# Input and gate norms on VectorE instead of ScalarE, in a one-layer hybrid decoder on eight cores

## What was changed

For every position the norm of x, (x - mean) * rstd, and the norm of gelu(v) are now one two-operation instruction each on VectorE, reading mean and rstd, where ScalarE computed scale * x + bias from rstd and -mean * rstd. GpSimd no longer computes -mean * rstd for these two. Of the eight turned blocks of x ScalarE now evacuates six and VectorE two (four and four for the samples). In ScalarE's list gelu of v and the copy of turned q and k now stand ahead of the closing norm of p-2. The output type and shape of everything are as before.

```diff
+def first_half(p):
+
+    return 4 if p == SMP else 6
...
         def tb(p, c):
 
-            if p == 0:
-                return bankbf(4 if c < 4 else 7)[:, (c % 4) * 128:(c % 4 + 1) * 128]
-            return bankbf(5 if c < 4 else 0)[:, (c % 4) * 128:(c % 4 + 1) * 128]
+            n, i = (0, c) if c < first_half(p) else (1, c - first_half(p))
+            return bankbf(((5, 0) if p else (4, 7))[n])[:, i * 128:(i + 1) * 128]
...
             def terms_x(p):
...
-                norm_terms(rstd2, nmr2, mv2, s_rsx)
+                inverse_std(rstd2, mv2).then_inc(s_rsx, 1)
...
             def terms_gv(p):
...
-                norm_terms(rstdg, nmrg, mvg, s_rsg)
+                inverse_std(rstdg, mvg).then_inc(s_rsg, 1)
...
             def transpose_x(p, half):
...
-                for c in range(4 * half, 4 * half + 4):
+                for c in range(first_half(p), 8) if half else range(first_half(p)):
...
         def act_program(e):
-            def norm_x(p):
-                e.wait_ge(s_rsx, p + 1)
-                if p:
-                    e.wait_ge(s_xT, p)
-                e.activation(out=xn, in_=xb(p), func=AF.Identity, bias=nmr2[:, 0:1], scale=rstd2[:, 0:1]).then_inc(s_xn, 1)
...
             def evac_x(p):
...
-                for c in range(4):
+                for c in range(first_half(p)):
...
-            def norm_gv(p):
-                e.wait_ge(s_rsg, p)
-                e.activation(out=gvf, in_=gvf, func=AF.Identity, bias=nmrg[:, 0:1], scale=rstdg[:, 0:1]).then_inc(s_gn, 1)
...
-            norm_x(0)
-            norm_x(1)
             evac_x(0)
...
-                if p + 1 < NPOS:
-                    norm_x(p + 1)
...
-                if mixed(p - 2) and early and p - 1 != SMP:
-                    norm_close(p - 2)
                 if early:
                     gelu_v(p)
                 if p - 1 == SMP:
                     copy_values_t()
                 if early:
                     copy_qk_t(p)
-                if p - 1 == SMP:
+                if mixed(p - 2) and early:
                     norm_close(p - 2)
...
                 if early:
-                    norm_gv(p)
                     table(AF.Exp, 1)
...
         def dve_program(e):
...
             def stats_x(p):
...
-                    e.wait_ge(s_rsx, p)
+                    e.wait_ge(s_xn, p)
...
+            def norm_x(p):
+
+                e.wait_ge(s_rsx, p + 1)
+                if p:
+                    e.wait_ge(s_xT, p)
+                e.tensor_scalar(out=xn, in0=xb(p), scalar1=mv2[:, 0:1], scalar2=rstd2[:, 0:1],
+                                op0=ALU.subtract, op1=ALU.mult).then_inc(s_xn, 1)
+
+            def norm_gv(p):
+
+                e.wait_ge(s_rsg, p)
+                e.tensor_scalar(out=gvf, in0=gvf, scalar1=mvg[:, 0:1], scalar2=rstdg[:, 0:1],
+                                op0=ALU.subtract, op1=ALU.mult).then_inc(s_gn, 1)
...
             def evac_x(p):
...
-                    for c in range(4, 8):
+                    for c in range(first_half(p), 8):
...
             def gate_stats(p):
...
-                    e.wait_ge(s_rsg, m - 1)
+                    e.wait_ge(s_gn, m - 1)
...
+            norm_x(0)
             stats_x(1)
             ada(2)
+            norm_x(1)
             ada(3)
...
+                if p + 1 < NPOS:
+                    norm_x(p + 1)
                 if early:
                     gate_stats(p)
...
                 if p + 1 < NPOS:
                     evac_x(p + 1)
+                if early:
+                    norm_gv(p)
                 if p + 2 < NPOS and p + 1 != SMP:
                     stats_x(p + 2)
```

More of the change, by code:

```diff
@@ L218, in build_nc @@
         rstd2 = sb("rstd2", [128, 1], F32)
-        nmr2 = sb("nmr2", [128, 1], F32)
         stg = sb("stg", [128, 12], F32)
@@ L222, in build_nc @@
         rstdg = sb("rstdg", [128, 1], F32)
-        nmrg = sb("nmrg", [128, 1], F32)
         st3 = sb("st3", [128, 12], F32)
```

## The computation

```python
def _project(h, w_in, pos, sgu_g, sgu_b):       # h = LN0(x) * (1 + scale1) + shift1
    z = h @ w_in
    q, k, v, zu, zv = jnp.split(z, [...], axis=-1)
    q = _rotary(q, pos); k = _rotary(k, pos)
    u = jax.nn.gelu(zu)
    gv = _layer_norm(jax.nn.gelu(zv), sgu_g, sgu_b)
    return q, k, v, u, gv

mix = jnp.concatenate([_attn_prompt(q, k, v, sinks), u * (tril(w_s) @ gv + b_s)], -1) @ w_o
x = LN1(ALPHA * x + gate1 * mix)
x = LN2(ALPHA * x + gate2 * _ffn(LN0(x) * (1 + scale2) + shift2))   # SwiGLU, D_FF 2816
```

## The kernel as it stood

| | |
|---|---|
| time, median of 3 runs (lowest to highest) | 857.14 us (855.41 to 858.77) |
| profiled execution, its own time beside its span | slowest core 860.7 us; the eight cores span 850.2 to 860.7 us |
| PE busy over the span | 775.9 us (90%) |
| DVE busy | 429.0 us (50%) |
| ACT busy | 336.0 us (39%) |
| POOL busy | 257.8 us (30%) |
| chain that ended last | PE 68%, DMA 10%, issue 7%, POOL 6%, DVE 6%, ACT 3% |

### One profiled run, no edit

The page is one execution under the profiler, slowest core; times in us unless marked ns, Lnnn a source line. Parts: engine busy times, 40 slices in busy tenths (PEclk is TensorE's granted clock), DMA queues, the critical chain, the costliest instruction groups (busy, mean ns, idle before and its releaser), DMA issues.

```text
span 860.7 us, 15519 instructions; the slowest of 8 cores (850.2 to 860.7 us)
## 1 busy us (share of the span) xinstructions
PE 775.9 (90%) x5227; PEld 436.1 (51%) x5227; DVE 429.0 (50%) x910; ACT 336.0 (39%) x582; POOL 257.8 (30%) x352
## 2 busy tenths in 40 slices
PE   0287989898999898999999999999999999999995
PEld 0233445454555454555546654665466546654872
DVE  2322377757776677524265427532753175316416
ACT  2135658978887878423102300340023102210210
POOL 1404257858776766630010001000100010001001
PEclk9997999989999899999999999999999999999998
DMA  9999969991239992799332002300230013002201
GB/s 148 151 172 187 151 82 193 192 193 54 90 113 180 185 210 82 163 220 186 70 119 101 2 1 106 115 2 1 90 132 2 1 74 123 1 1 74 75 2 49
DMA packets 48887, 87.98 MB, mean 102 GB/s; under 512 B 9493, under 2 KB 29941, under 8 KB 48778
## 3 DMA queue, kind: packets, MB, share of 16 engines
q0 software_dynamic: 33904, 37.62, 31.1%
q1 hardware_dynamic: 14906, 49.37, 17.6%
HBM read 106.25 MB, written 20.32 MB: 147 GB/s over the span
## 4 chain that ended last, share of the span: by engine, by line
PE 68%; DMA 10%; issue 7%; POOL 6%; DVE 6%; ACT 3%; DVEq 0%; SPq 0%; POOLq 0%; ACTq 0%
PE ps L984 18%; PE ps L957 16%; PE ps L961 16%; PE ps L759 7%; PE ps L922 4%; DMA RX<-w_up 3%; DMA W<-w_in 3%; PE ps L729 2%; DMA expsink<-sinks 2%; DMA RX<-xp 1%; POOL RX L594 1%; DMA x1d<-RX 1%; POOL rstd L556 1%; PE ps L844 1%; POOL RH L606 1%
## 5 line engine op out<-in xcount | busy, mean ns | idle before, releaser
L1231 ACT ACTIVATE sg<-ps 128x384 f32<-128x384 f32 (+1 forms) x132 | 62.0, 471 | 332.1 <-PE ps L957 332.1
L1508 DVE TENSOR_TENSOR RH<-sg,ps 128x384 bf16<-128x384 f32 (+1 forms) x132 | 70.0, 531 | 175.2 <-PE ps L961 133.6
L984 PE MATMUL ps<-W,RH 128*128 128x512 bf16 x704 | 152.9, 379 | 0.0
L759 PE MATMUL ps<-W,RH 128*128 128x512 bf16 (+1 forms) x552 | 121.1, 370 | 5.7 <-POOL RH L625 1.5
L984 PEld LDWEIGHTS ps<-W,RH 128*128 128x128 bf16 x704 | 68.8, 98 | 82.4
L554 POOL TENSOR_SCALAR rsP<-mvP 128x1 f32<-128x1 f32 x17 | 13.6, 797 | 294.0 <-DVE mvP L1317 287.6
L957 PE MATMUL ps<-RH,RX 128*128 128x384 bf16 (+1 forms) x528 | 92.8, 319 | 2.2 <-DMA RX<-w_up 1.7
L961 PE MATMUL ps<-RH,RX 128*128 128x384 bf16 (+1 forms) x528 | 92.7, 319 | 0.0
L957 PE MATMUL ps<-RH,WA 128*128 128x384 bf16 (+1 forms) x528 | 91.9, 317 | 0.1
L961 PE MATMUL ps<-RH,WA 128*128 128x384 bf16 (+1 forms) x528 | 91.9, 317 | 0.0
L759 PEld LDWEIGHTS ps<-W,RH 128*128 128x128 bf16 x552 | 53.9, 102 | 60.2 <-issue 17.9
(11 more groups left out here) (176 smaller groups left out, 984.3 us busy)
## 6 DMA issues: line engine op xcount, KB each, us to landing
RX<-w_ada POOLq DMA_DIRECT2D x12, 1024.0 KB, 24.8
RR<-x1d SPq DMA_DIRECT2D x24, 512.0 KB, 3.9
x1d<-RX SPq DMA_DIRECT2D x17, 512.0 KB, 6.0
yp<-RR SPq DMA_DIRECT2D x15, 512.0 KB, 2.7
RX<-xp SPq DMA_DIRECT2D x12, 512.0 KB, 6.5
xa<-x1d SPq DMA_DIRECT2D x10, 512.0 KB, 5.5
W<-w_down POOLq DMA_DIRECT2D x2, 2048.0 KB, 29.2
WA<-w_gate POOLq DMA_DIRECT2D x1, 2816.0 KB, 29.7
```

What stands on the lines that cost most here:

```text
L759: ins = e.matmul(out=out[:, 0:w], lhsT=hT[:, k, :], rhs=w_in_sb[:, k, c0:c0 + w], start=(k == 0), stop=(k == 7))
L984: ins = e.matmul(out=bank(b + half), lhsT=hidT[:, f, t * 128:(t + 1) * 128], rhs=wd_sb[:, f, half * 512:(half + 1) * 512], start=(f == 0), ...
L1231: e.activation(out=sg[:, (f % 2) * 384:(f % 2) * 384 + N], in_=bank(2 * (f % 2))[:, 0:N], func=AF.Silu).then_inc(s_si, 1)
L1508: e.tensor_tensor(out=hidT[:, f, 0:N], in0=sg[:, (f % 2) * 384:(f % 2) * 384 + N], in1=bank(2 * (f % 2) + 1)[:, 0:N], op=ALU.mult).then_in ...
```

## Forecast, written ahead of the run

TensorE, busy 64.8 of 70 us in the mixer stage, left about 1 us in a 14.9 us step. Up to 0.5 us lost against about 0.4 us saved a step gave +1 us over 16 steps: 858 us, range 846 to 868.

## Measured

The kernel now needs 2.5% more time.

The changed kernel takes 879.07 us (median of 4 runs, 878.04 to 880.65) where the kernel before took 857.73 us (855.41 to 858.77). The ratio is 1.0251, 95% interval 1.0227 to 1.0275: slower by 21.3 us. Forecast were 858 us and a range of 846 to 868 us. Medians here and in the experiments are over all executions; the ratios and their intervals leave out those in which the cores of a whole die were granted a lower TensorE clock and took longer.

A forecast was written before the change was run, and what follows sets the result against it.

The forecast's parts named there:

- at most 1.4 us and 0.7 us by its 0.69 us for 512 f32 columns: What both norms, of x and of v, were to add to VectorE in a mixer step; 0.5 us of evacuation leaves it.
- waits for GpSimd: Norm of v on VectorE: GpSimd first finishes a 2.35 us gain product, then 1.1 us of terms; statistics and close stand behind.
- I estimate the close 1 us later, with 0.5 us of slack in front of the rotation, so up to 0.5 us a step lost: VectorE's list in the mixer: norm of v delays the close and then the rotation, up to 0.5 us a step lost.
- The sum itself: Up to 0.5 us lost against about 0.4 us saved a step, put at +1 us over 16 steps.
- The strongest way to the other side: VectorE's list becomes the loop of each step, 0.7 us longer over 16 steps, 868 us; slower by over 0.5% had 0.37.
- About 0.4 us a step that gelu of v, coming 1.5 us sooner, saves before the turning of x: ScalarE's new order in the mixer: earlier gelu of v was to save about 0.4 us a step.
- The norm of x falls into waits that it has: On VectorE the norm of x was to fit into existing waits, 1.4 us before its evacuation of x.
- come at most 0.2 to 0.3 us sooner: ScalarE's exponentials, table load and copy of q, k, v: 0.8 us goes and 0.75 us comes between turned blocks and exponentials.

## Looking back

### Why the prediction was wrong

The kernel took 879.1 us where 857.7 us were measured before and 858 us forecast. The main cause of the 21.3 us is a wait between VectorE and GpSimd. VectorE's one-instruction norm of v (gelu of v, 512 columns) took 2.14 us in the mean instead of 0.54 us. In GpSimd's list a 2.35 us bias addition stands right behind the small term that this norm waits for, so it starts 0.14 us before the norm, and the norm is held up until it ends. When that addition was made to wait for the norm, and nothing else was changed, the norm took 0.54 us and the kernel 868.4 instead of 879.1 us. That is 10.7 us, half of the loss. TensorE's pause before q and k are turned, 12.9 to 16.5 us a core before and 28.7 to 30.7 us after, was 15.4 to 16.6 us in that run on the six cores at full clock. The second cause is ScalarE's new order, 7.7 us when it alone was changed in the kernel before.

Point by point:

- **The norms cost "at most 1.4 us and 0.7 us by its 0.69 us for 512 f32 columns", and the norm of v "waits for GpSimd".** This is the step that failed, by the term of 0.7 us. The prediction saw that the norm waits for the terms that GpSimd computes, and took it that the two engines then work side by side; the bias addition that follows those terms in GpSimd's list is not in it. Its size was taken from other VectorE instructions on 512 f32 columns, 0.69 us. Alone, the instruction is even faster, 0.54 us, and the norm of x on 1,024 columns takes 0.80 us where 1.4 us were allowed for. But these two are held up by GpSimd: the norm of v took about 2.49 us where a 2.35 us GpSimd addition had begun 0.14 us before, as in most of the 17 steps, and 0.54 us where GpSimd was idle. VectorE's statistics of v, on the same 512 f32 columns, took 0.69 us with such a GpSimd instruction under way or not, so the 0.69 us came from instructions that did not wait here. The Trainium skill, in "SBUF — State Buffer", section "Who interferes with whom", says that a VectorE instruction in a two-port mode and a GpSimd instruction exclude each other for the whole instruction, and that whichever is issued first goes first; it counts the operation used here among those that can enter such a mode. By that rule the trace agrees: the wait lasts to the end of GpSimd's instruction and not for a share of it (where the addition had begun 1.57 us before the norm, the norm took 1.06 us). No run here put the same instruction at one-port speed, so that the mode is what makes it wait is cited and not shown.

- **"I estimate the close 1 us later, with 0.5 us of slack in front of the rotation, so up to 0.5 us a step lost".** The chain was the right one, mis-sized. With the wait, VectorE's list sets the step: TensorE's pause before turning q and k went from 12.9 to 30.4 us, and plain steps (4 to 6) grew from a mean of 14.7 to 16.7 us. With the wait gone these steps are 14.9 us. (The sum itself, 0.5 less 0.4 us over 16 steps, is 1.6 us and not 1.) The strongest way to the other side, VectorE's list as the loop at 0.7 us a step and 868 us, was the right mechanism; it left out the collision, and so gave 11 us where 21 were measured. That the kernel without the collision takes 868.4 us does not bear it out: VectorE's list no longer sets its plain steps.

- **"About 0.4 us a step that gelu of v, coming 1.5 us sooner, saves before the turning of x".** Wrong in sign. ScalarE's new order alone, in the kernel before, costs 7.7 us (865.8 against 858.2, ratio 1.0109). The closing norm comes later, so GpSimd's gain product does, and the terms of v behind it: the norm of v then waits 9.7 us for them instead of 0.6 us (8.8 to 10.2 us over the eight cores). That chain is read from the trace; the cost of the order is measured. The forecast's 1.5 us sooner for gelu of v counted what the order frees and not what it delays. A clear gain stands in one step only. In step 14 the kernel before waited 1.65 us for gelu of v and soon after ran the output projection at a granted clock of 0.50, the lower level of 1.2 GHz; that step takes 19.9 us before and, with the order changed and no such stretch in it on any core, 16.6 us. The kernel before in step 14:

```profile
core 4: us, PE busy (x) PEld busy (x) DVE busy (x) ACT busy (x) POOL busy (x), PEclk, DMA share, GB/s
298.00:301.40 3.40, 3.40 (x10) 1.20 (x9) 0.48 (x2) 3.37 (x7) 3.19 (x3) 0.50 1.05 145
```

```profile
293.04 0.38 PE L753 MATMUL ps<-ident,RH 128*128 128x128 bf16 x4 [1.65 <-ACT RH L1191]
...
298.04 5.30 PE L922 MATMUL ps<-W,RH 128*128 128x512 bf16 x14
```

- **"The norm of x falls into waits that it has".** Right. Put back on ScalarE alone it left the kernel at 879.2 us, and beside the new order it added nothing to the order's own cost (1.0085 with it, 1.0109 without). Where GpSimd's gain product starts just before it, it waits: 2.5 us instead of 0.8. With the old order of ScalarE's list put back that was so in most steps, 16.4 us a core instead of 1.9. That kernel took 885.1 us, but its slowest cores were granted 0.81 of the clock for most of 160 us; its cores at full clock took 872.3 us in the mean, against 874.2 us for the change. So in the change as made the new order has a cost of its own and also keeps the norm of x clear of GpSimd.

- **ScalarE saves 1.3 us, but the exponentials and what stands behind them "come at most 0.2 to 0.3 us sooner".** Right in that no gain followed, though its own figures, 0.83 less 0.75 us, give 0.1 us and not 0.2 to 0.3. The two additional blocks cost 9 us where ScalarE also kept the norm of v (873.5 against 864.5 us) and nothing that could be measured where it did not (868.4 against 866.6 us).

The wait (10.7 us, measured inside the change) and the order (7.7 us, measured in the kernel before) make 18.4 of the 21.3 us. They were measured in different surroundings and need not add up exactly. The same account without the slowest core, by the means of all core times at a clock of 0.97 or more: 853.0 us before and 874.2 after; the wait 12.1 us and the order 6.8 us, 18.9 of 21.2. The other 2 to 3 us stay open.

### What to carry to other kernels

Before work is moved to VectorE beside a busy GpSimd, look at what GpSimd starts at the same moment. If its list goes straight on from the small term that VectorE waits for to a long product, a tenth of a microsecond decides whether a 0.5 us instruction takes 2.5 us, and it did so in 12 or 13 of 17 steps. Letting GpSimd's long, unhurried instruction wait for VectorE's short one is a one-line cure and gave half of the loss back. Compare runs at an equal granted clock, core by core: here the change with ScalarE's old order looked 6 us worse than the change by its slowest core, and at an equal clock it was 2 us better. An engine that was relieved may also be the one that starts a third engine's work, so reordering its list has to be followed through that third engine.

### What the runs showed of the hardware

- VectorE's tensor_scalar on f32 operands in SBUF took 0.54 us for 512 columns and 0.80 us for 1,024, with bf16 output in the second, where the statistics and two-operand products of the same kernel take 0.69 us for 512.
- Its wait for a 2.35 us GpSimd instruction is for all that is left of it. Begun 0.14, 0.51 and 1.57 us after the GpSimd instruction, the norm of v took 2.49, 2.13 and 1.06 us, and ended each time 0.28 to 0.29 us after it (after the change, core 2).
- Not every VectorE instruction waits so. The statistics on 512 f32 columns took 0.69 us with a GpSimd instruction on 1,024 columns under way or with GpSimd idle, and the evacuation of a turned block from PSUM 0.34 us in both cases.
- GpSimd was also held up, though less: where the norm of x had begun first, the product that should take 2.35 us took 2.83 us.

```profile
181.28 0.81 DVE L1317 TENSOR_SCALAR RH<-RX,mv,rstd 128x1024 bf16<-128x1024 f32 x1
181.47 2.83 POOL L596 TENSOR_TENSOR RX<-RX,lnv 128x1024 f32<-128x1024 f32 x1 [1.55 <-ACT RX L1228]
```

These two lines are from the kernel with the changed norms and ScalarE's old order.
